# Alternating the solves of two pairs of chunks, an inversion without heads, and 44 unread identity products

### Which function is being tuned?

```python
def step(S, inp):                      # RWKV-7, per head, 64x64 state
    r_t, w_t, k_t, v_t, av_t, bv_t = inp
    sa = jnp.einsum('bhvk,bhk->bhv', S, av_t)
    S = S * w_t[:, :, None, :] + sa[..., None] * bv_t[:, :, None, :] + v_t[..., None] * k_t[:, :, None, :]
    return S, jnp.einsum('bhvk,bhk->bhv', S, r_t)
...
mix = jnp.concatenate([ya, yb], axis=-1) @ w_out[l]
h = layer_norm(ALPHA * h + mix, ln1_g[l], ln1_b[l])
ffn = conv_ffn(h, w_ffn_up[l], conv_w[l], conv_b[l], w_ffn_down[l])
```

### What does the change do?

The list of steps is made in another order. The first four pieces of the inversion follow each other, and the other six stand between jobs of the recurrence alone: the tokens and triangles of pairs 0, 1 and 2, and the first chunk's whole chain. Only `S_0`, `S_1`, `E_0` and `E_1` of the heads stand ahead of `invd`. Behind it, a written list `two_pairs()` alternates the solves of pairs 1 and 2 and then of 3 and 4, and the remaining steps of the heads are merged into it. And in front of the jobs `nu`, `u`, `kx` (two each), `T` and `zy` (one each) TensorE multiplies the identity by itself into the job's own slot, 128 columns, which the job then overwrites: 8 + 10 + 10 + 8 + 8 = 44 products.

```diff
+def two_pairs():
+
+    steps = [("u0", 1), ("u0", 2), ("nu", 1), ("nu", 2), ("u", 1), ("u", 2), ("kx", 1), ("tk", 3, 0), ("qg", 1), ("hy", 1)]
+    steps += [("tk", 3, 1), ("ka", 3), ("kx", 2), ("zy", 1), ("tk", 4, 0), ("zy", 2), ("tk", 4, 1), ("u0", 3), ("qg", 2), ("hy", 2)]
+    steps += [("ka", 4), ("u0", 4), ("zy", 3), ("nu", 3), ("zy", 4), ("nu", 4), ("u", 3), ("u", 4), ("kx", 3), ("qg", 3), ("hy", 3)]
+    return steps + [("kx", 4), ("zy", 5), ("zy", 6), ("qg", 4), ("hy", 4), ("zy", 7), ("zy", 8)]
...
-EARLY_ATTENTION = 24
+BUSY = {"nu": 2, "u": 2, "kx": 2, "T": 1, "zy": 1}
...
-    inversion = [("inv", n) for n in range(len(INV_PIECES))] + [("invd",)]
-    pairs = stage(0) + [("bo",), ("br",)] + attention()[:4] + stage(1) + attention()[4:14] + solve(0) + turn(0) + attention()[14:EARLY_ATTENTION] + stage(2)
-    steps += merged(pairs, inversion)
-    rwkv = solve(1) + merged(turn(1) + stage(3), solve(2))
-    rwkv += merged(turn(2) + stage(4), solve(3)) + merged(turn(3), solve(4)) + turn(4)
-    return steps + merged(rwkv, attention()[EARLY_ATTENTION:])
+    pieces = [("inv", n) for n in range(len(INV_PIECES))]
+    heads = attention()
+    between = [stage(0), stage(1), [("bo",), ("br",)], solve(0) + turn(0)[:1], turn(0)[1:], stage(2)]
+    steps += pieces[:4]
+    for piece, jobs in zip(pieces[4:], between):
+        steps += jobs + [piece]
+    return steps + heads[:4] + [("invd",)] + merged(two_pairs(), heads[4:])
...
+            def keep_busy(job, n):
+
+                for _ in range(n):
+                    pe.matmul(slot(job)[:, 0:P], ident[:, :], ident[:, :], start=True, stop=True)
+
...
                     if not (kind in IN_PAIRS and which[0] % 2):
                         begin(name_of(step))
+                        keep_busy(name_of(step), BUSY.get(kind, 0))
                     mine[kind](name_of(step), *which)
```

### What did one profiled run look like?

The page is one execution under the profiler, slowest core; times in us unless marked ns, Lnnn a source line. Parts: engine busy times, 40 slices in busy tenths (PEclk is TensorE's granted clock), DMA queues, the critical chain, the costliest instruction groups (busy, mean ns, idle before and its releaser), DMA issues.

```text
span 417.4 us, 6998 instructions; the slowest of 8 cores (410.7 to 417.4 us)
## 1 busy us (share of the span) xinstructions
PE 323.5 (77%) x2881; PEld 226.2 (54%) x2881; DVE 202.9 (49%) x355; ACT 125.8 (30%) x224; POOL 92.3 (22%) x141
## 2 busy tenths in 40 slices
PE   0137986889979769926677898977985999999981
PEld 0136556389968668615465797877422333445320
DVE  2887039799966985486654224413423012032105
ACT  1572235579743203532032234512000021011000
POOL 4772503076744104783000000000001000000001
PEclk9999999799989969965556558955795999999997
DMA  7759971010300004094030000575179999999100
GB/s 192 181 148 266 241 185 50 2 39 14 101 0 2 0 11 95 10 316 181 1 116 13 2 2 3 157 300 143 61 226 323 330 336 320 334 342 383 73 0 25
DMA packets 37699, 57.67 MB, mean 138 GB/s; under 512 B 11838, under 2 KB 24275, under 8 KB 37669
## 3 DMA queue, kind: packets, MB, share of 16 engines
q1 hardware_dynamic: 37381, 56.19, 43.6%
q10 hardware_dynamic: 288, 1.05, 1.0%
HBM read 56.42 MB, written 0.80 MB: 137 GB/s over the span
## 4 chain that ended last, share of the span: by engine, by line
PE 46%; issue 29%; DVE 14%; ACT 3%; POOL 3%; DMA 3%; POOLq 0%; DVEq 0%; SPq 0%; ACTq 0%
PE slot L1482 32%; PE slot L1558 4%; PE slot L1591 3%; PE slot L1689 3%; DMA xin<-x_rows 3%; PE slot L1645 2%; POOL h_tok L694 2%; POOL mv L683 1%; PE slot L1824 1%; DVE Xi L1296 1%; DVE Ti L1294 1%; DVE Lb L1313 1%; DVE KT L1221 1%; DVE kiT L1169 1%; DVE BT L1224 1%
## 5 line engine op out<-in xcount | busy, mean ns | idle before, releaser
L683 POOL TENSOR_TENSOR mv<-mv,mhalf 128x1 f32<-128x1 f32 (+2 forms) x7 | 9.6, 1377 | 225.9 <-DVE mv L1077 225.9
L1482 PE MATMUL slot<-hT_hi,w_hi 128*128 128x264 f32 x176 | 52.6, 299 | 4.9 <-issue 2.9
L1482 PE MATMUL slot<-hT_lo,w_hi 128*128 128x264 f32 x176 | 51.3, 291 | 0.0
L1482 PE MATMUL slot<-hT_hi,w_lo 128*128 128x264 f32 x176 | 51.2, 291 | 0.0
L1482 PEld LDWEIGHTS slot<-hT_hi,w_hi 128*128 128x128 f32 x176 | 34.5, 196 | 7.5 <-issue 4.2
L1482 PEld LDWEIGHTS slot<-hT_lo,w_hi 128*128 128x128 f32 x176 | 34.6, 197 | 0.0
L1482 PEld LDWEIGHTS slot<-hT_hi,w_lo 128*128 128x128 f32 x176 | 34.5, 196 | 0.0
L480 POOL TENSOR_TENSOR w_lo<-w_raw,w_hi 128x1024 fp32r<-128x1024 f32 x10 | 24.5, 2448 | 30.4 <-ACT w_hi L807 30.3
L1515 PE MATMUL slot<-ident,h_tok 128*128 128x128 f32 (+1 forms) x32 | 7.2, 406 | 25.8 <-POOL h_tok L694 25.8
L1482 PE MATMUL slot<-diag,Pb 66*128 66x66 f32 (+2 forms) x80 | 14.7, 371 | 11.3 <-DVE diag L1322 11.3
L1447 DVE TENSOR_TENSOR tap_terms<-slot,parT 128x512 f32<-128x512 f32 (+1 forms) x6 | 3.6, 642 | 37.8 <-PE slot L1893 37.8
(11 more groups left out here) (314 smaller groups left out, 763.7 us busy)
## 6 DMA issues: line engine op xcount, KB each, us to landing
w_raw<-w_in SPq DMA_DIRECT2D x10, 512.0 KB, 6.8
raw_keys<-w_ffn_up SPq DMA_DIRECT2D x9, 512.0 KB, 9.4
raw_keys<-w_ffn_up SPq DMA_DIRECT2D x9, 384.0 KB, 12.5
raw_parts<-w_ffn_up SPq DMA_DIRECT2D x6, 512.0 KB, 19.4
raw_pairs<-w_ffn_up SPq DMA_DIRECT2D x6, 512.0 KB, 9.7
raw_parts<-w_ffn_down SPq DMA_DIRECT2D x6, 512.0 KB, 15.1
raw_pairs<-w_ffn_down SPq DMA_DIRECT2D x5, 512.0 KB, 13.4
w_win<-w_in SPq DMA_DIRECT2D x4, 512.0 KB, 5.9
```

Source lines behind the costliest of these rows:

```text
L683: pool.tensor_tensor(mv[0:r, k, 3:4], mv[0:r, k, 2:3], mhalf[0:r, :], ALU.pow).then_inc(s("rstd"), 1)
L1482: last = pe.matmul(dst, a, b, start=n == 0, stop=n == len(pairs) - 1)
```

### What were the times without the change?

| what | value |
|---|---|
| time, median of 3 | 418.47 us |
| time of the profiled execution | 419.14 us |
| span of its slowest core (5) | 417.4 us |
| cores, shortest and longest span | 410.7 and 417.4 us |
| TensorE busy, whole span | 323.5 us (77%) |
| VectorE busy, whole span | 202.9 us (49%) |
| ScalarE busy, whole span | 125.8 us (30%) |

### What happened to the run time?

The edit saved 4.4% of the run time.

The changed kernel ran at 0.9555 of the time before, interval 0.9507 to 0.9603: 18.6 us less of 418.6 us, so 400.0 us. I read core 1, one of the undisturbed cores (span 394.8 us), where nothing else is said.

The account below looks back on a forecast made before the run. The prediction took TensorE, mostly at the low clock, to bound the reordered stretch from 220 to 290 us. Its terms, -6 -5 +7 -14 = -18 us, gave 401 us, range 389 to 416.

Parts of the forecast that it names:

- predicted start of the solves: First term: the inverse's transpose, which the solves need, starts at 197 us, some 15 us earlier than 212.5 us.
- predicted price of the heads moved behind it: Within the first term: 15 us of head work moves behind the inverse, some 6 us of tokens and triangle ahead.
- the forecast of -6: First term, net: earlier start of the solves less the work moved behind the inverse, -6 us.
- The alternation, predicted at -5 us: Second term: alternating two pairs closes half of some 11 us of idle TensorE between 220 and 290 us, -5 us.
- the 7 us of the forecast: Third term: 44 products take 16 us at low clock, a third to half in waits: +5 to +10, summed as +7.
- the forecast was 14: Fourth term: denser work keeps TensorE's clock up for two thirds of about 41 us that ran low, -14 us.
- The single price: Third term's basis: one identity product of 128 columns takes about 0.37 us at the low clock.
- The other side that the prediction named: Clock stays at 0.50 throughout, products cost 16 us, time 427 us; slower was given 0.10.

### Why was the prediction right in its sum, and what its terms were worth?

**The main cause.** The time fell by 18.6 us (ratio 0.9555, interval 0.9507 to 0.9603), and most of it because the heads left the inversion. From the copy that begins the inversion to the transpose that ends it 48.2 us passed before and 32.0 us after, and the stretch behind, to the end of the output projection, stayed at 97 us. With this part alone the kernel took 402.7 us (0.9639, interval 0.9614 to 0.9664), 15.1 us less. With only this part undone it took 415.0 us (0.9943). All combinations, as ratios to the kernel before:

| | solves in turn | solves alternate |
|---|---|---|
| heads inside the inversion, no products | 1 | 0.9867 |
| heads inside, 44 products | 1.0336 | 0.9943 |
| inversion without heads, no products | 0.9639 | 0.9693 |
| inversion without heads, 44 products | 0.9851 | 0.9555 |

The last 3.5 us, from 0.9639 to 0.9555, come from alternation and products together. These two intervals lie only just apart (0.9603 and 0.9614), and the runs come from different chips, so that share is small and less certain than the first. What a part is worth depends on what stands beside it. Undone in the finished kernel, the new inversion costs 16.2 us, the alternation 12.4 us and the products 5.8 us; but where the solves already alternate and there are no products, the new inversion brings only 7.3 us (0.9867 to 0.9693).

**The predicted start of the solves, right.** It was put at 197 us for the inverse's transpose; it came at 191.1 to 196.8 us on the eight cores, 16 us earlier behind its copy.

**The predicted price of the heads moved behind it, too high.** The prediction took 15 us of head work in and 6 us of one pair's tokens and triangle out, 9 us more for TensorE, and so let only 6 of the 15 us through. TensorE's busy time behind the transpose grew by only 3.8 us with the inversion changed alone, and by 3.6 us with it changed in the alternating order (medians of 8 cores, clock 0.69 to 0.71). It had 1332 records there against 1318 before, 14 more: one of the two pairs of transposes and outputs that the prediction moved stood behind the transpose already (the piece of the chain that starts at 211.07 us, with the transpose at 212.5 us), so with the prediction's own prices 4.2 (logits) + 3.8 + 1.4 - 6 = 3.4 us went in, not 9. The rest hangs on TensorE's idle time. With the solves in turn it fell from 12.5 to 9.6 us, the stretch stayed at 97.0 us, and all 15.1 us came through. With alternating solves it rose from 7.9 to 10.1 us, the stretch grew from 91.9 to 98.2 us, and 7.3 us came through. So the forecast of -6 is near what this part brought beside the alternation, but in part by luck: the work was put too high, and the idle time that came back was left out. VectorE's busy time in the stretch rose from 31.1 to 36.8 us without making it longer in the first case.

**The alternation, predicted at -5 us, right alone.** Alone it took 5.5 us off (0.9867), and the idle time of TensorE behind the inverse fell from 13.5 us (core 5) to 8.2 us (core 1) at an unchanged clock of 0.69. On top of the new inversion, without the products, it brought nothing: 0.9693 against 0.9639, with 10.4 us idle against 10.2 us (core 1 of each). There more heads stand between the jobs of one solve; that they had filled the same waits fits these numbers, but no run varied it alone. With the products as well it was worth 12.4 us (0.9851 to 0.9555), and there through the clock and not through waits: behind the inverse 0.76 became 0.85 and TensorE's busy time fell from 100.0 to 90.2 us, while its idle time was 5.5 us before and 6.5 us after (medians of 8 cores). The terms are not additive, and the prediction added them.

**The products and the clock, predicted at +7 and -14 us, right in sign for this combination only.** Products in front of the alternating list behind the new inversion took off 5.8 us (0.9693 to 0.9555). On core 1 the clock granted behind the inverse rose from 0.71 to 0.86. The products take 15.0 us of the chain of waits there, twice the 7 us of the forecast, yet eighty records more made TensorE only 2.05 us busier, so its other work took some 13 us less (an estimate from these two numbers; the forecast was 14), and 4.1 us of idle time went. The single price was too low: a product of 128 columns was put at 0.37 us at the low clock, worked out from twenty records that are ten products; it measured 0.575 us in a pair and 0.72 us alone. In every other order the products cost: 14 us in the kernel before (431.4 us), 8.9 us with the new inversion and solves in turn, 3.2 us with the old inversion and alternation. The clock behind the inverse (medians of 8 cores) tells the orders apart: with alternating solves the products raised it from 0.69 to 0.83 and from 0.71 to 0.85, with solves in turn only from 0.70 to 0.72 and from 0.70 to 0.76. Why the alternating order catches the clock and the other does not is open.

**The other side that the prediction named** was a clock that stays low, with products that cost their price. The run with the products alone in the old order comes nearest: 431.4 us, at a clock behind the inverse of 0.72 on core 0, where the kernel before had 0.69 to 0.73 by core. It was a real danger and the trace before could not rule it out.

**In sum** -6 -5 +7 -14 = -18 us met the measured -18.6 us. Counted in the order alternation, inversion, products with their clock, the measured steps are -5.5, -7.3 and -5.8 us, close to -5, -6 and -7. Counted with the inversion first they are -15.1, about 2 the other way, and -5.8 us. Both ways of counting are fair, so a total that is met does not bear out its terms.

That the clock follows TensorE's activity is also what the Trainium skill states ("TensorE: Matmul & The Clock Gate", Part 1: The HAM clock gate). The traces agree only in part: the products raised the clock behind the inverse from 0.71 to 0.85, but in the changed kernel TensorE's records fill 10.00 of 10 us from 200 to 210 us and from 210 to 220 us, and the clock granted is 0.50 in both. The same section of the Trainium skill states that the moment of the rise varies by about half a microsecond from run to run, because what watches the activity runs free of the kernel. With products and the solves in turn, core 0 had the high clock from 208 us and core 3 only at about 225 us, the same work 88.2 and 107.8 us long: a spread far too wide to be put down to that alone.

### What carries over to other kernels?

Clear a serial chain on one engine (here VectorE's inversion) of everything that does not wait for it, if what is moved can be put where other engines have gaps. How much comes through depends on whether those gaps are still free: 15.1 us here with the solves in turn, only 7.3 us where alternating solves had used them already. The chain's shortening and the stretch behind it can each be read from one length per core. Products that only keep TensorE busy are a bet on the clock: the same 44 ranged from -5.8 to +14 us with the order around them, so judge them last, in the final order, and on the slowest core. And when a change has parts that fill the same gaps, measure the combinations; their single effects do not add.

### What did the runs show of the hardware?

- The granted clock splits cores of one execution that do the same work: with solves in turn and products, spans ran from 386.6 to 408.8 us, mean clocks from 0.949 to 0.885. In the changed kernel too, cores 0 and 7 fell back to 0.50 for some 13 us at 255 to 270 us, and their stretch behind the inverse was 104.0 and 103.3 us long, against 96.1 us on core 1.
- A full TensorE was not enough for the high clock here. In the changed kernel its records left no gap from 196 to 220 us on core 1 and the clock stayed at 0.50; in the kernel before likewise from 240 to 250 us on core 5. What about the work before 222 us holds the clock down (the small products of 32 rows, or something else) was not tried and stays open.
- An identity product of 128x128 in float32 leaves two records in the trace. In pairs it takes 0.575 us at the low and 0.32 us at the full clock (1.15 and 0.64 us for two); alone between other jobs mostly 0.72 and 0.42 us.
